# Rebuilding the mixer loop of a hybrid decoder kernel: value units beside key tiles, heads spread over 24 units, carried state on GpSimd

## The diff under test

In an own step the value units are put beside key tiles 1 to 8, and the key transposes beside tiles 10 to 13. All four chunks of mixed values, the merges and the out projection of the step before also go beside key tiles. The 16 heads are spread over 24 units (`sv`, `u` and gate b): two heads, then one unit with none. The carried state is scaled on GpSimd into two buffers. The scores go to another bank. The merged rows are written into `svg`. ScalarE issues the stores of the out projection, from three buffers. Norms and gates of the next step move into the head units. Loads and scaling of x are spread over the step. In the router the count of rows is read early and the tables are added one step later. The rest of the diff renames semaphores and adapts waits.

```diff
                 bs8 = sb(pam, "bs8", [128, 8])
                 wsTf = sb(pam, "wsTf", [128, 8, 128])
                 wsP = sbn(pam, "wsP", 2, [128, 8, 128], BF16)
-                Cb = sb(pam, "Cb", [128, 2, 257], BF16)
+                Cb = sbn(pam, "Cb", 2, [128, 2, 257], BF16)
                 PT = sb(pam, "PT", [128, 128], BF16)
                 den = sb(pam, "den", [128, 4])
                 hss = sb(pam, "hss", [128, 16])
...
                     pe.wait_ge(h_mul, 16 * (s - PS))
                 if u % 2 and kind == "zT":
                     pe.wait_ge(h_mul, 16 * (s - PS + 1))
+                if u % 2 == 0 and kind == "zT":
+                    pe.wait_ge(PT_rdy, 16 * (s - PS + 1))
                 tr_uses.append((kind, s, c))
                 tr_of[(kind, s, c)] = banks[3 + 2 * (u % 2)][:].bitcast(BF16)
                 return tr_of[(kind, s, c)]
...
                 c, h = n // 4, n % 4
                 u = 16 * (s - PS) + n
                 pe.wait_ge(qk_rdy, KQ(s, 15))
-                pe.wait_ge(ein_v, EIN(s))
+                pe.wait_ge(ktok_rdy, 4 * s + 4)
                 pe.wait_ge(PT_rdy, u)
                 for dc in range(2):
-                    ins = pe.matmul(G[:, 128:256], lhsT=kb(s)[:, 2 * h + dc, c * 128:(c + 1) * 128],
+                    ins = pe.matmul(banks[3][:, 128:256], lhsT=kb(s)[:, 2 * h + dc, c * 128:(c + 1) * 128],
                                     rhs=qT[:, 2 * h + dc, c * 128:(c + 1) * 128], start=dc == 0, stop=dc == 1)
                 ins.then_inc(s_ps, 1)
 
                 pe.wait_ge(PT_rdy, u + 1)
                 pe.matmul(num_bank[:, 0:257], lhsT=PT[:], rhs=vb(s)[:, c, h, :], start=True, stop=False)
                 pe.wait_ge(Cb_rdy, u + 1)
-                pe.matmul(num_bank[:, 0:257], lhsT=qT[:, 2 * h, c * 128:(c + 1) * 128], rhs=Cb[:, 0, :], start=False,
+                pe.matmul(num_bank[:, 0:257], lhsT=qT[:, 2 * h, c * 128:(c + 1) * 128], rhs=Cb[n % 2][:, 0, :], start=False,
                           stop=False)
-                pe.matmul(num_bank[:, 0:257], lhsT=qT[:, 2 * h + 1, c * 128:(c + 1) * 128], rhs=Cb[:, 1, :], start=False,
+                pe.matmul(num_bank[:, 0:257], lhsT=qT[:, 2 * h + 1, c * 128:(c + 1) * 128], rhs=Cb[n % 2][:, 1, :], start=False,
                           stop=True).then_inc(num_ps, 1)
                 pe.wait_ge(C_upd, 2 * (KV(s, n) - 1))
                 for dc in range(2):
                 bk = tr_bank("zT", s, c)
                 pe.wait_ge(z_rdy, 4 * (s - PS) + c + 1)
                 for i in range(8):
-                    ins = pe.transpose(out=bk[:, i * 128:(i + 1) * 128], in_=zb[:, i * 128:(i + 1) * 128], identity=identb[:])
+                    ins = pe.transpose(out=bk[:, i * 128:(i + 1) * 128], in_=svg[:, c, i * 128:(i + 1) * 128], identity=identb[:])
                 ins.then_inc(zT_ps, 1)
 
             def out_unit(s, j):
...
                         if 4 <= i < 8:
                             state(s - 1, i - 4)
                     else:
-                        if i == 0:
-                            mix(s - 1, 3)
-                        if 2 <= i < 6:
-                            merged_T(s - 1, i - 2)
-                        if 6 <= i < 14:
-                            out_unit(s - 1, i - 6)
-                for j in range(8):
-                    token_unit("v", s, j, v_ps)
-                    if j < 4:
-                        key_T(s, j)
+                        if i < 4:
+                            mix(s - 1, i)
+                        if 5 <= i < 9:
+                            merged_T(s - 1, i - 5)
+                        if i >= 9:
+                            out_unit(s - 1, i - 9)
+                    if 1 <= i < 9:
+                        token_unit("v", s, i - 1, v_ps)
+                    if 10 <= i < 14:
+                        key_T(s, i - 10)
+                if s > PS:
+                    out_unit(s - 1, 7)
                 for j in range(8):
                     token_unit("o", s, j, o_ps)
                 for j in range(8):
                     token_unit("ga", s, j, ga_ps)
-                for n in range(16):
-                    head_scores(s, n)
-                    if n < 8:
-                        token_unit("sv", s, n, sv_ps)
+                for t in range(24):
+                    n = 2 * (t // 3) + t % 3
+                    if t % 3 < 2:
+                        head_scores(s, n)
+                    if s + 1 < NS and t == 14:
+                        gates(s + 1)
+                    if t < 8:
+                        token_unit("sv", s, t, sv_ps)
+                    elif t < 16:
+                        token_unit("u", s, t - 8, u_ps)
                     else:
-                        token_unit("u", s, n - 8, u_ps)
-                    head_out(s, n)
-                if s + 1 < NS:
-                    gates(s + 1)
-                for j in range(8):
-                    token_unit("gb", s, j, gb_ps)
+                        token_unit("gb", s, t - 16, gb_ps)
+                    if t % 3 < 2:
+                        head_out(s, n)
                     if s + 1 < NS:
-                        if j == 1:
+                        if t == 16:
                             norm_bc(s + 1)
-                        if j == 3:
+                        if t == 18:
                             cums(s + 1)
-                        if j == 4:
+                        if t == 19:
                             gates_T(s + 1)
-                        if j == 6:
+                        if t == 21:
                             scales_bc(s + 1)
-                    if j >= 5:
-                        mix(s, j - 5)
+            for c in range(3):
+                mix(NS - 1, c)
             mix(NS - 1, 3)
             for c in range(4):
                 merged_T(NS - 1, c)
...
+                act.activation(out=rsv[:], in_=rst[:], func=AF.Exp, scale=-0.5).then_inc(nm_a, 1)
 
             def head_norm(s):
                 m = s - PS
                 act.wait_ge(h_sq, 16 * (m + 1))
                 table(AF.Ln)
-                act.activation(out=hrt[:], in_=hss[:], func=AF.Ln, scale=1.0 / 256, bias=epsc[:, 0:1]).then_inc(hr_a, 1)
-                act.wait_ge(hr_a, 2 * m + 1)
+                act.activation(out=hrt[:], in_=hss[:], func=AF.Ln, scale=1.0 / 256, bias=epsc[:, 0:1]).then_inc(nm_a, 1)
+                act.wait_ge(nm_a, 4 * m + 3)
                 if m:
                     act.wait_ge(z_rdy, 4 * m)
                 table(AF.Exp)
-                act.activation(out=hr[:], in_=hrt[:], func=AF.Exp, scale=-0.5).then_inc(hr_a, 1)
+                act.activation(out=hr[:], in_=hrt[:], func=AF.Exp, scale=-0.5).then_inc(nm_a, 1)
 
             def copy_zT(s, c):
                 m = s - PS
             def out_copy(s, j):
                 u = 8 * (s - PS) + j
                 act.wait_ge(out_ps, u + 1)
-                if u >= 2:
-                    act.wait_ge(x1_st[u % 2], 16 * (u // 2))
-                act.copy(out=x1o[u % 2][:], in_=bank_of[("out", s, j)][:]).then_inc(out_ev, 1)
+                if u >= 3:
+                    act.wait_ge(x1_st[u % 3], 16 * (u // 3))
+                act.copy(out=x1o[u % 3][:], in_=bank_of[("out", s, j)][:]).then_inc(out_ev, 1)
+
+            def store(s, j):
+                g, c = j // 4, j % 4
+                u = 8 * (s - PS) + j
+                r0 = (4 * (s - PS) + c) * 128
+                act.wait_ge(out_ev, u + 1)
+                act.dma_start(out=x1s[r0:r0 + 128, g * 512:(g + 1) * 512], in_=x1o[u % 3][:]).then_inc(x1_st[u % 3], 16)
 
             def mem_norm():
                 act.wait_ge(main_in, 48)
...
                             key_tok(s - 1, 2 * i - 4)
                             key_tok(s - 1, 2 * i - 3)
                     else:
-                        if 2 <= i < 6:
-                            copy_zT(s - 1, i - 2)
-                        if 6 <= i < 14:
-                            out_copy(s - 1, i - 6)
+                        if 5 <= i < 9:
+                            copy_zT(s - 1, i - 5)
+                        if i >= 9:
+                            out_copy(s - 1, i - 9)
+                        if i >= 10:
+                            store(s - 1, i - 10)
+                    if 1 <= i < 9:
+                        values(s, i - 1)
+                    if 10 <= i < 14:
+                        key_tok(s, i - 10)
                     if s == PS or i:
                         silu(*tile_before(s, i))
                     if i % 4 == 3:
                         square(s + 2, i // 4)
                 silu(s, 15)
-                for j in range(8):
-                    values(s, j)
-                    if j < 4:
-                        key_tok(s, j)
+                if s > PS:
+                    out_copy(s - 1, 7)
+                    store(s - 1, 6)
+                    store(s - 1, 7)
                 for j in range(8):
                     out_gate(s, j)
                 for j in range(8):
```

(192 more changed lines are left out.)

40 lines of the change are left out of this document (16 added, 24 removed).

## What the kernel has to compute

```python
def hybrid_mixer(xn, ...):
    proj = xn @ w_in
    qk, v, o, i_pre, f_pre, u, sv, gates = jnp.split(proj, SPLIT_POINTS, axis=-1)
    qk = jax.nn.silu(causal_depthwise_conv(qk, conv_w, conv_b))
    q, k = jnp.split(qk, 2, axis=-1)
    h = mlstm_chunkwise(q, k, v, i_pre + b_i, f_pre + b_f)   # 4 heads of 256, chunks of 128:
        # s = (q k^T) * dexp;  num = s v + inter_w * (q C);  h = num / max(|den|, exp(-m))
        # C_new = decay * C + sum ws k v^T      (carried from chunk to chunk)
    y_a = rmsnorm(h, mh_norm_g) * jax.nn.sigmoid(o)
    y_b = gelu(u) * (tril(w_s) @ rmsnorm(gelu(sv), sgu_norm_g) + b_s)   # within chunks of 128
    g_a, g_b = jnp.split(jax.nn.sigmoid(gates + b_gate), 2, axis=-1)
    return (g_a * y_a + g_b * y_b) @ w_out

x = x + hybrid_mixer(rmsnorm(x), ...)                # (2, 8192, 1024)
x = x + memory_cross_attention(rmsnorm(x), ...)      # 256 memory tokens
x = x + hierarchical_moe(rmsnorm(x), ...)            # 32 experts, top 2 of one group
return rmsnorm(x, norm_f_g)
```

## Baseline

| | |
|---|---|
| time, median of 3 runs | 2758.7 us (2756.0 to 2765.38) |
| the profiled execution | 2769.18 us, its span 2768.1 us |
| cores | 2735.1 to 2768.1 us, granted TensorE clock 0.840 to 0.850 |
| PE (TensorE) busy | 1844.2 us, 67% |
| DVE (VectorE) busy | 1240.4 us, 45% |
| ACT (ScalarE) busy | 1089.1 us, 39% |
| POOL (GpSimd) busy | 798.2 us, 29% |
| GpSimd, scaling a 128x512 tile of x (f32 to bf16) | 1566 ns each |
| chain that ended last | PE 30%, DMA 26%, DVE 19%, issue 13%, POOL 7%, ACT 3% |

### One profiled run, no edit

How to read it: one execution, slowest core, us unless ns; L and a number is a source line. 1 busy time by engine, 2 the same in 40 slices (tenths; PEclk the granted TensorE clock), 3 DMA queues, 4 the chain that set the end, 5 groups by cost and what they waited for, 6 DMA issues and landing times.

```text
span 2768.1 us, 44089 instructions; the slowest of 8 cores (2735.1 to 2768.1 us)
## 1 busy us (share of the span) xinstructions
PE 1844.2 (67%) x13368; PEld 1118.3 (40%) x13368; DVE 1240.4 (45%) x2558; ACT 1089.1 (39%) x1955; POOL 798.2 (29%) x969
## 2 busy tenths in 40 slices
PE   1687787888687777777786468675166566656540
PEld 0343443444333333333343245553155455545530
DVE  0455565555757547637737036655521111111118
ACT  1565666666544543443453145342022111212213
POOL 3333333333121231241121232200244433334410
PEclk9888898999899989999899678777588877878875
DMA  8566565768322431342331673211749999999969
GB/s 184 115 121 134 124 155 121 148 134 224 123 107 78 139 133 71 119 141 77 115 114 62 195 160 107 84 54 46 151 91 184 184 182 187 186 184 180 186 205 313
DMA packets 140932, 388.84 MB, mean 140 GB/s; under 512 B 34839, under 2 KB 65943, under 8 KB 118816
## 3 DMA queue, kind: packets, MB, share of 16 engines
q0 software_dynamic: 74704, 165.80, 34.0%
q1 hardware_dynamic: 56784, 186.67, 20.5%
q10 hardware_dynamic: 9216, 33.56, 3.7%
HBM read 680.56 MB, written 87.03 MB: 277 GB/s over the span
## 4 chain that ended last, share of the span: by engine, by line
PE 30%; DMA 26%; DVE 19%; issue 13%; POOL 7%; ACT 3%; DVEq 1%; SPq 1%; ACTq 0%; POOLq 0%
PE bank L557 9%; DMA s_wring_<-w2r 7%; DVE s_cacc L1588 6%; PE bank L537 6%; DMA s_wring<-w2r 5%; PE bank L950 4%; DMA s_xt<-xseq 2%; DMA s_xTs<-xT_seq 2%; PE bank L832 2%; DMA s_yin<-x1s 2%; POOL s_xTb L2130 2%; DMA x1s<-s_x1o 2%; DMA s_wring<-yk 2%; DVE s_Cm L1606 1%; PE bank L964 1%
## 5 line engine op out<-in xcount | busy, mean ns | idle before, releaser
L557 PE MATMUL bank<-s_wsb,s_xTb 128*128 128x512 bf16 x1536 | 374.8, 399 | 36.8 <-DMA s_wsb<-wst 17.4
L1588 DVE SCALAR_TENSOR_TENSOR s_cacc<-s_pre,s_convw,s_cacc 128x512 f32<-128x512 f32 x480 | 360.3, 751 | 42.3 <-ACT s_cacc L1053 6.8
L2061 DVE TENSOR_TENSOR s_hgT<-bank,s_silu 128x512 bf16<-128x512 f32 x64 | 44.1, 691 | 517.6 <-PE bank L950 517.3
L950 PE MATMUL bank<-s_xbT,s_wring_ 128*128 128x128 bf16 x2304 | 162.7, 241 | 127.5 <-DMA s_wring_<-w2r 127.5
L557 PEld LDWEIGHTS bank<-s_wsb,s_xTb 128*128 128x128 bf16 x1536 | 150.2, 102 | 217.1 <-issue 89.3
L2130 POOL TENSOR_SCALAR s_xTb<-s_xTs,s_gmix 128x512 bf16<-128x512 f32 x128 | 200.3, 1566 | 95.9 <-DMA s_xTs<-xT_seq 95.3
L950 PEld LDWEIGHTS bank<-s_xbT,s_wring_ 128*128 128x128 bf16 x2304 | 158.0, 110 | 129.6 <-issue 129.6
L537 PE MATMUL bank<-s_xTb,s_Wk 128*128 128x512 bf16 x768 | 207.8, 420 | 2.3 <-ACT s_mnT L1186 2.3
L950 PE MATMUL bank<-s_xbT,s_wring 128*128 128x128 bf16 x1792 | 135.3, 250 | 109.0 <-DMA s_wring<-w2r 98.3
L1578 DVE TENSOR_TENSOR s_pre<-bank,s_rbc 128x512 f32<-128x512 f32 x160 | 110.1, 688 | 213.3 <-PE bank L537 203.5
L1053 ACT ACTIVATE s_cacc<-s_pre,s_convb,s_convw 128x512 f32<-128x512 f32 x160 | 129.8, 811 | 191.5 <-DVE s_pre L1578 191.2
(11 more groups left out here) (315 smaller groups left out, 3498.5 us busy)
## 6 DMA issues: line engine op xcount, KB each, us to landing
s_wsb<-wst SPq DMA_DIRECT2D x74, 1024.0 KB, 4.9
s_xt<-xseq ACTq DMA_DIRECT2D x64, 512.0 KB, 4.4
s_xTs<-xT_seq SPq DMA_DIRECT2D x128, 256.0 KB, 4.2
s_wring_<-w1r POOLq DMA_DIRECT2D x18, 1024.0 KB, 13.4
s_wring_<-w3r POOLq DMA_DIRECT2D x18, 1024.0 KB, 18.8
s_wring_<-w2r POOLq DMA_DIRECT2D x18, 1024.0 KB, 24.3
wst<-w_in POOLq DMA_DIRECT2D x16, 1024.0 KB, 14.0
s_wring<-yk SPq DMA_DIRECT2D x32, 512.0 KB, 14.4
```

The lines of the kernel that those rows point to most:

```text
L557: ins = pe.matmul(bk[:], lhsT=xin(s)[:, kc, c * 128:(c + 1) * 128], rhs=w[:, kc, off:off + 512], start=kc == 0, stop=kc == 7)
L950: ins = pe.matmul(banks[2 * (n % 2) + m][:, fc * 128:(fc + 1) * 128], lhsT=w[:, kc, fc * 128:(fc + 1) * 128], rhs=xbT[n % 2][:, kc, :], st ...
L1588: dve.scalar_tensor_tensor(out=cacc[n % 4][:], in0=pre[n % 4][:, j:j + 512], scalar=convw[:, ci, j:j + 1], in1=cacc[n % 4][:], op0=ALU.mul ...
L2061: dve.tensor_tensor(out=flat(hgT[n % 2]), in0=banks[2 * (n % 2) + 1][:], in1=slt[n % 2][:], op=ALU.mult).then_inc(hg_rdy, 1)
```

## Expected

TensorE's waits in the four own steps were taken to lie on the path. Terms 55 + 40 - 15 - 8 - 8 + 5 - 5 gave 64 us less: 2695 us, range 2645 to 2742.

## Timing with the edit

The kernel now needs 7.5% less time.

The changed kernel took 2557.32 us (median of 4 runs) where the kernel before took 2761.15 us in the runs beside it. The ratio is 0.9254, with a 95% interval from 0.9224 to 0.9284. That is 204 us less. The forecast was 2695 us, and its range began at 2645 us: the direction was right and the size three times too small. The profiled execution took 2550.28 us, with cores from 2517.7 to 2549.2 us. Some executions of every kernel run slower at a lower granted clock: the ratios leave them out, and the medians are over all executions.

The account below looks back on a forecast made before the run.

Parts of the forecast that it names:

- What the change acts on: The mixer's four own steps, about 740 to 1545 us, where TensorE's waits were said to lie on the path.
- The stores of the out projection: Own steps: TensorE's 22.1 us of waits for the out copy were named; the stores got no term.
- Key, value and out part: Own steps: value units beside key tiles 1 to 8 hide VectorE's taps; 55 us less.
- Heads: Own steps: 40 of 61.2 us of masked-score waits gone; norms and table loads cost 15, first carried-state waits about 8.
- The end of the last step: Three mixed chunks that had lain beside gate units are taken there; 8 us more.
- The clock: A denser TensorE may get a lower clock (0.91 and 0.86 in two windows); 5 us taken off the gain.
- Router: Reordering in the router gives 5 us less.
- The strongest way to the other side: Own steps: carried states late on GpSimd, each head waits about 1.5 us, 96 us in 64 heads; 2790 us; slower 0.05.

## Afterwards

### Why the prediction was wrong in size

The prediction said faster by 64 us, 59 of it in the four own steps and 5 in the router; it was faster by 204 us. The main cause is in two parts. 67 us come from the 12 first steps, which build only keys, values and carried state, and there from one pair of GpSimd instructions. 128 us come from the 4 own steps, which compute everything: TensorE waited less for output copies, key transposes, masked scores and merges, and its clock rose from 0.91 to 0.97 as waits of several microseconds went.

- **What the change acts on: missed.** The prediction placed the change in the own steps alone. The change also moves, in the 12 first steps, the scaling of x ahead of a halo copy on GpSimd: the lines `halo_in(n + 4)` and `scale_x(s + 2, i)` change places, in a spot that the diff above leaves out. Before, TensorE waited for scaled x at the start of each step, 168.3 us in all with 54.3 us of start-up. With these two lines swapped alone in the kernel before, the first steps ended at 607.7 us in place of 674.9, and the kernel took 2694.59 us, ratio 0.9716. That this equals the forecast of 2695 us for the whole change is chance. The profile page of the kernel before has the two lines that point there, a wait of 168.3 us of the gate matmuls for scaled x and 584.7 us that GpSimd's halo copies waited for VectorE's convolution taps; the prediction's rows are all from the own steps.
- **The stores of the out projection: no term in the sum.** The prediction named the wait of 22.1 us for the out copy and gave the stores on ScalarE from three buffers no term of their own. With the stores back on GpSimd and two buffers, the own steps took 772.0 us in place of 732.5. Of the parts undone one at a time this was the largest.
- **Key, value and out part: the mechanism held, the term was too small and laid to one cause.** The prediction gave this part (key and query tiles, value units, and the out projection of the step before) 55 us, all for value units beside the key tiles, whose work on TensorE hides the taps. The part took 369 us in four steps before and 296 after, 73 less. With the value units and key transposes alone put back behind the key tiles it grew by 44 us, the gate units behind it took 15 less, and the own steps took 27 more. The waits for merges were 15.4 us with value units beside the key tiles and 30.2 without, those of the key transposes 0.6 and 15.7. With the stores alone put back this part grew by 32 us.
- **Heads: the waits went as forecast, the time followed only in part, and a larger saving in that part had no term.** The prediction gave 40 us for fewer waits for masked scores, less 15 for ScalarE's norms between the heads and 8 for the carried state on GpSimd. The waits fell from 61.2 to 19.4 us, and the first carried state of each step cost 11.5 us of waits. But with the 16 heads on 16 units and the carried state on VectorE again, and the norms left in their new place, the own steps took only 17 us more (749.9 against 732.5), where 40 less 8 is 32: the head and gate b part grew by 24 us, and the key, value and out part became 5 us shorter. No run tested the 15 us; ScalarE's table loads in the own steps were 24 before and 25 after. The head and gate b part as a whole, from the first scores to the next step, became 61 us shorter in four steps, 336 to 275. The 37 us beyond the 24 had no term in the sum and no run of their own; what the change moves there besides is the place of the mixed values and of the next step's gates.
- **The end of the last step: did not cost.** The prediction took off 8 us because three mixed chunks no longer lie beside gate units there. From the last matmul of gate b to the last of the out projection it took 34.8 us before and 34.6 after: the merges there came closer together, and three waits of 1.93 us between them became 0.57 us each.
- **The clock: wrong sign.** The prediction took off 5 us because a denser TensorE might be granted less, from two windows of the kernel before, busy for 68.08 us at a granted clock of 0.91 and for 73.02 us at 0.86. Both hold 330 matmuls, so they can as well be read the other way: at the lower clock the same matmuls take longer. It was granted more: 0.97 in place of 0.91 in the own steps, 0.94 in place of 0.88 in the first. TensorE's busy time in the own steps fell from 658 to 607 us on the cores shown (639 to 658 us over all cores before, 604 to 614 after) for the same matmuls. Behind a wait of 7.57 us, 8 matmuls of 512 columns took 3.57 us at a granted clock of 0.50, the 1.2 GHz level; without one they took 1.89 us at 1.00, the 2.4 GHz level. The Trainium skill, TensorE: Matmul & The Clock Gate, section "HAM oscillation — how this bites in real kernels" (HAM is its name for the block that throttles the clock), tells of a kernel in which the wait between two bursts of matmuls throttled the array, so that each next burst started cold. The trace agrees, with 3.57 against 1.89 us.
- **Router: direction right, too small.** Forecast 5 us; cross-attention and router together became 18 us shorter, 438.4 to 420.7. The traces show that the router's wait for transposed rows fell from 43.0 to 1.9 us and that TensorE's wait for the exponentials rose from 14.4 to 34.3 us; no run took this apart.
- **The strongest way to the other side, GpSimd late with the carried state in every head: did not happen.** GpSimd was late only for the first head of each step, 4 times, 2.9 us at most and 11.5 us in all where 96 us were feared, though one scaling takes 1581 ns there and 495 ns on VectorE.

Of the 128 us of the own steps, value units, stores and heads undone together account for 103 us (835.2 us in place of 732.5). The old order of x loads on top of that added nothing (829.6 us). Some 25 to 31 us stay without an experiment of their own. With the three parts undone the head and gate b part was still 38 us shorter than before and the key, value and out part 22 us longer, which points to the place of the mixed values and of the next step's gates; that cause stays open.

### What to carry to other kernels

Read the waits over the whole span, and read the change for every loop it touches: the cheapest gain here, 67 us, was an instruction that waited in line behind another one's semaphore on an engine 29% busy. When work is moved so that TensorE waits less, count the long waits separately from the short ones: here one of 7.57 us cost itself and then 1.7 us in the 8 matmuls that ran at half speed behind it, while behind waits of about 1 us the same 8 matmuls kept to 1.89 us. Undo parts together as well as singly: three parts undone one by one cost 84 us, together 103, and undoing the spread of the heads alone cost nothing.

### What the runs showed of the hardware

TensorE was granted the higher clock where its long waits went, and not simply where it idled least. With two GpSimd lines swapped and the same matmuls in less time, the clock of the first steps rose from 0.88 to 0.93. In the own steps two runs have about the same idle time and different clocks. With both parts of the heads undone TensorE idled 129 to 152 us, by core, of 756 us, and was granted 0.96 to 0.98. With the value units and key transposes put back behind the key tiles it idled 133 to 141 us of 760 us and was granted 0.93 to 0.95.

The waits differ in kind. In the first of these runs 58.5 us of them come in 60 pieces for masked scores, of at most 2.1 us. In the second the masked scores take 19.7 us, and waits of up to 9.5 us for key transposes, 4.6 us for evictions and 4.1 us for merges stand beside them. With the stores put back, where the out copy was waited for in pieces of up to 6.9 us, the clock was 0.94 to 0.95 and the idle time 145 to 161 us. That the clock follows the long waits rather than their sum is read from these runs; none changed the length of the waits alone.

GpSimd took 1581 ns to scale one carried state (128x514, f32 to bf16), and VectorE 495 ns. The own steps were still 9 us shorter with this work on GpSimd, where TensorE waited for it 4 times in 64.
